# Hybrid decoder layer on eight cores: weight requests moved ahead, waits carried by instructions, and a new written-out order

## The chip, the cores and the metric

The kernel runs on one Trainium2 chip, on all 8 cores, in one launch. Each core computes one of the 8 batch elements and never talks to the others. The time is device microseconds of the slowest core. A core has five instruction queues: TensorE (PE in the profile), VectorE (DVE), ScalarE (ACT), GpSimd (POOL) and SyncE (SP, which here only issues DMAs). Each queue runs its own instructions strictly in the order of the program, and semaphores are all that ties one queue to another.

## The reference

Per core the input is `x` of 2048 tokens by 1024. What is computed:

```python
h = rmsnorm(x, norm_in_w)
proj = h @ w_in                      # 1024 -> 8208 columns
qkv = silu(causal_conv4(proj[q,k,v]))   # 8 heads x 128
q = l2norm(q) * 128**-0.5; k = l2norm(k)
beta = sigmoid(b); g = -exp(A_log) * softplus(a + dt_bias)
# chunks of 64 tokens (the kernel takes 128): solve (I + A) [u w] = rhs,
# A lower triangular; then a scan over chunks with a 128 x 128 state per head
o = rmsnorm(gated_delta_rule(q, k, v, g, beta)) * silu(z)
y_c = B * (causal_conv3(C * h_c) + b) * silu(z_c)   # 8 channel groups x 128
return rmsnorm(x + concat(o, y_c) @ w_out, final_norm_w)
```

## The kernel before

**Stages.** The opening norms 16 tiles of 128 tokens and turns them into `hT` (TensorE transposes against an identity). Then come 32 *units*, `n = 4 * head + block`, each for one head and 512 tokens; beside head unit n runs block m = n of the gated convolution branch. Last, 16 output tiles t of 32 matmuls each (`out`, L857) over `wo`.

**One unit on TensorE** has 146 matmuls: four projections of 8 (`wh`, names Pk, Pq, Pv at L679 and Z at L707), four of 8 for the convolution branch (`wc`, c0 to c3, L843), three tap convolutions (L692, Ck first), transposes and Gram products of k, the inverse of the triangular matrix (L755, first product named Q, which reads `UV`), the scan over four chunks (L800 to L818) and the norm product N. The units are pipelined: the inverse of unit n stands mostly in unit n+1 and n+2, its scan in n+3.

**The way to Q** crosses four queues. VectorE masks the Gram matrix into `Xf`; SP stores it to `scr_x` and loads its 16 x 16 diagonal blocks as `Xb`; GpSimd inverts them by 15 pairs of small steps that depend on each other (the *solve*, L572 to L584, result `UVb`); SP stores that to `scr_uv` and loads it as `UVc`; VectorE spreads it over the diagonal of `UV` (L1190); TensorE's Q waits for it.

**Weights.** `wh` and `wc` are single buffers of four quarters each (k, q, v, z and the four of the convolution branch). A head lasts four units, so that in each unit n = 4 * head - 1 (here called a *boundary*) all eight quarters are used for the last time and requested anew for the next head, by GpSimd, each behind a wait for the last matmul that reads it (`weights`, `group_weights`, L511 and L515). In the same unit GpSimd also builds the taps of the next head (`taps`, L521, 12 small operations). There are seven boundaries: units 3, 7, ... 27. GpSimd also multiplies the convolution branch's result into `mc` (L627), which SP stores.

**The order** on every queue is written out by hand: each piece of work is a generator that yields a nominal time before it issues, and `play` always advances the one with the lowest time. The numbers ahead of the program (`T = 21.92` per unit, `PROJ`, `SOLVE`, `WEIGHTS`, ...) are only used to sort; nothing waits for them. `bank_table` gives out PSUM banks by the same numbers.

**Waits.** Before the change every `wait_ge` is an instruction of its own, ahead of the operation that needs it. `Count.wait` does the same for an engine that waits for its own last result, as in every step of the solve.

Of the kernel before, what the change touches and what calls it, by code (L numbers as in the profile page):

```python
# [25 lines left out]
CONV = {"k": 6.55, "q": 6.57, "v": 16.89}
Z_AT = 12.91
BLOCK = (2.96, 10.32, 14.51, 18.73)
STEP, TAP = 0.34, 0.37
TURN_K, GRAM, TURN_V = 10.1, 11.22, 29.84  # L30
WINDOW, DECAY = 26.44, 21.19
SUB = 0.3
# [2 lines left out]
INV = {"Q": 47.37, "QT": 48.06, "Q2": 52.77, "QU": 53.38, "Q2T": 56.45, "Q2W": 59.19, "Q4T": 59.47, "Q4W": 61.26}
KEYS_AT, SCAN, TILE = 64.03, 66.06, 5.5
NORM_AT, ROOT_AT, OUT_AT = 86.91, 88.84, 92.25
C_COPY, C_MUL, C_TAPS, C_GATE, C_SILU, C_MIX = 4.94, 5.97, 7.22, 6.29, 2.48, 18.43
Q_SQUARE, O_SQUARE, O_GATE = 11.41, -7.22, 6.85
P_COPY, C_SILU_K, C_SILU_Q, C_SILU_V, Z_SILU = 0.11, 0.38, -40.45, 2.36, 0.42  # L40
K_SCALE, G_DIAG, G_NORM, G_MASK, G_MASK2, V_SCALE = 4.59, -8.03, 1.94, -28.9, -11.23, 2.29
W_ROW, X_OUT, X_IN, X_OFF, UV_OUT, UV_IN, ROWS = -10.96, 17.46, 20.91, 20.54, 16.92, -6.63, 19.18
I_COPY, I_SUM, WK_COPY = 1.1, 1.01, 0.95
IJ, GJ = 0.17, 0.2
Y_AT, KY_AT, QS_AT, S_AT, WV_AT = 0.19, 2.25, 2.52, 3.96, -0.54
TAIL, ZERO, U_SPLIT = 10.36, -8.48, -5.77
STORE = -0.63
# [1291 lines left out]
```

## Time and profile before

| what | value |
|---|---|
| median of 3 runs | 1005.25 us (1003.5 to 1005.92) |
| the profiled execution's own time | 1009.17 us |
| its span on the slowest core (core 3) | 1007.6 us |
| spans of the eight cores | 971.6 to 1007.6 us |
| TensorE busy | 901.8 us, 89% |
| VectorE, ScalarE, GpSimd busy | 60%, 56%, 51% |
| mean granted TensorE clock of core 3 | 0.975 |

The profiled execution took 1.6 us more than its span and 3.9 us more than the median. A busy TensorE in this profile need not be at its peak, since matmuls overlap and their ends are modelled; what can be relied on is the spacing of their starts and the idle time with what ended it. In a bracket at a row's end stand the idle time of that engine just before it and what released it.

### The profile page before, as it was taken

What the parts mean: (1) busy time and instruction counts of PE and PEld (TensorE: products, weight loads), DVE (VectorE), ACT (ScalarE), POOL (GpSimd) and SP (SyncE); (2) the same over time, 40 slices, a digit from 0 to 9 for tenths busy, and PEclk for the clock granted to TensorE, in tenths of its full rate; (3) what the DMA queues carried; (4) which work ended last, traced back from release to release, by engine and by line L of the source; (5) the groups of instructions that cost most, each with busy time, mean ns of one, the idle gap of its engine ahead of it and who ended that gap; (6) DMA issues with size and microseconds to landing.
All of it is one profiled execution on the core that took longest, in us unless ns stands there. A gap on an engine that the chain in (4) does not pass through costs nothing.

```text
span 1007.6 us, 22965 instructions; the slowest of 8 cores (971.6 to 1007.6 us)
## 1 busy us (share of the span) xinstructions
PE 901.8 (89%) x5445; PEld 625.2 (62%) x5445; DVE 607.9 (60%) x1478; ACT 564.1 (56%) x1088; POOL 512.6 (51%) x1370
## 2 busy tenths in 40 slices
...
DMA packets 114400, 88.01 MB, mean 87 GB/s; under 512 B 73280, under 2 KB 90464, under 8 KB 114272
## 3 DMA queue, kind: packets, MB, share of 16 engines
...
q0 software_dynamic: 12368, 21.01, 13.4%
...
## 4 chain that ended last, share of the span: by engine, by line
PE 67%; DMA 14%; issue 6%; DVE 6%; POOL 5%; ACT 2%; SPq 1%; DVEq 0%; POOLq 0%; ACTq 0%
PE p_pb L843 16%; PE p_pb L679 14%; PE p_pb L857 11%; PE p_pb L692 7%; PE p_pb L755 7%; DMA s_UVc<-scr_uv 4%; PE p_pb L707 3%; DMA s_xt<-x 3%; DMA s_wc<-wsg 3%; DMA scr_uv<-s_UVb 2%; POOL s_tw L577 2%; POOL s_UVb L580 2%; PE p_pb L743 1%; ACT s_junk L871 1%; DMA s_Xb<-scr_x 1%
## 5 line engine op out<-in xcount | busy, mean ns | idle before, releaser
L843 PE MATMUL p_pb<-s_hT,s_wc 128*128 128x512 bf16 x1024 | 356.1, 392 | 6.0 <-DMA s_wc<-wsg 6.0
L679 PE MATMUL p_pb<-s_hT,s_wh 128*128 128x512 bf16 x768 | 248.7, 395 | 7.4 <-DMA s_wh<-wsg 7.4
L577 POOL TENSOR_TENSOR s_tw<-s_Xb,s_UVb 32x15 f32<-32x15 f32 (+7 forms) x480 | 148.9, 310 | 141.6 <-DMA s_Xb<-scr_x 81.6
L580 POOL TENSOR_TENSOR s_UVb<-s_UVb,s_tw 32x15 f32<-32x15 f32 (+7 forms) x480 | 154.7, 322 | 70.0 <-POOL s_tw L577 2.1
L843 PEld LDWEIGHTS p_pb<-s_hT,s_wc 128*128 128x128 bf16 x1024 | 92.2, 98 | 69.7 <-issue 19.6
L1217 DVE SCALAR_TENSOR_TENSOR s_S<-s_S,s_egl,p_pb 128x128 fp32r<-128x128 f32 x128 | 43.8, 342 | 134.6 <-PE p_pb L810 134.2
L857 PE MATMUL p_pb<-s_wo,s_ml 128*128 128x512 bf16 x512 | 120.2, 385 | 2.9 <-DMA s_ml<-scr_mix 2.9
L679 PEld LDWEIGHTS p_pb<-s_hT,s_wh 128*128 128x128 bf16 x768 | 71.0, 99 | 77.0 <-issue 31.6
L707 PE MATMUL p_pb<-s_hT,s_wh 128*128 128x512 bf16 x256 | 88.3, 386 | 0.0
L1010 ACT ACTIVATE s_yv<-p_pb,s_pk 128x128 fp32r<-128x128 f32 x128 | 47.9, 374 | 61.0 <-PE p_pb L805 57.4
L857 PEld LDWEIGHTS p_pb<-s_wo,s_ml 128*128 128x128 bf16 x512 | 46.7, 99 | 56.0 <-issue 5.7
L643 PE MATMUL p_pb<-s_identb,s_hb 128*128 128x128 bf16 x128 | 16.2, 305 | 53.2 <-DVE s_hT L1069 28.6
L755 PE MATMUL p_pb<-s_Xoff,s_UV 128*128 128x128 f32 x128 | 45.0, 441 | 20.4 <-DVE s_UV L1190 20.4
L1256 DVE SCALAR_TENSOR_TENSOR s_acc<-s_xp,s_cw,s_acc 128x512 f32<-128x512 f32 x64 | 57.3, 895 | 3.9 <-DVE s_acc L1251 0.5
L1190 DVE TENSOR_TENSOR s_UV<-s_UVc,s_diagm 128x512 fp32r<-128x512 f32 x64 | 42.5, 705 | 28.1 <-DMA s_UVc<-scr_uv 28.0
L1013 ACT ACTIVATE s_o<-p_pb 128x512 fp32r<-128x512 f32 x32 | 19.2, 599 | 69.3 <-PE p_pb L818 69.3
L692 PE MATMUL p_pb<-s_xpv,s_dgv 128*128 128x512 f32 x128 | 57.1, 481 | 0.0
L1205 DVE TENSOR_TENSOR s_W<-s_W,p_pb 128x512 fp32r<-128x512 f32 x64 | 43.6, 682 | 21.1 <-PE p_pb L755 21.1
L565 POOL TENSOR_TENSOR s_Xoff<-s_Xf,s_offm 128x512 fp32r<-128x512 f32 x32 | 42.2, 1319 | 25.6 <-DVE s_AQ L1151 25.5
L992 ACT CAST s_Q<-p_pb 128x512 fp32r<-128x512 f32 x64 | 37.2, 581 | 30.8 <-PE p_pb L755 30.8
L810 PE MATMUL p_pb<-s_yv,s_Ks 128*128 128x128 f32 x128 | 52.4, 410 | 1.8 <-ACT s_yv L1010 1.8
L947 ACT ACTIVATE s_zs<-p_pb 128x512 bf16<-128x512 f32 x32 | 19.1, 598 | 60.3 <-PE p_pb L707 60.3
...
## 6 DMA issues: line engine op xcount, KB each, us to landing
...
```

Source lines behind the costliest of these rows:

```text
L577: own.up(pool.tensor_tensor(out=tw[:, 0:i, i:16], in0=x[:, 0:i, i:i + 1].to_broadcast([32, i, 16 - i]), in1=u[:, i:i + 1, i:16].to_broadca ...
L580: own.up(pool.tensor_tensor(out=u[:, 0:i, i:16], in0=u[:, 0:i, i:16], in1=tw[:, 0:i, i:16], op=ALU.subtract))
L679: i = pe.matmul(bank(key)[:, :], lhsT=wh[:, "qkv".index(s), c, :], rhs=hT[:, c, blk(tb)], start=(c == 0), stop=(c == 7))
L692: i = pe.matmul(bank(key)[:, :], lhsT=dg[s][:, j, :], rhs=xp[s][:, j:j + 512], start=(j == 0), stop=(j == 3))
L707: i = pe.matmul(bank(key)[:, :], lhsT=wh[:, 3, c, :], rhs=hT[:, c, blk(tb)], start=(c == 0), stop=(c == 7))
L755: i = pe.matmul(bank((name, n))[:, tok(j)], lhsT=left[:, j, :], rhs=right[:, j, :], start=True, stop=True)
L810: pe.matmul(PB[b][:, 0:128], lhsT=Ks[r][:, j, :], rhs=yv[j % 2][:], start=True, stop=True).then_inc(full[b], 1)
L843: i = pe.matmul(bank(key)[:, :], lhsT=wc[:, col, ch, :], rhs=hT[:, ch, blk(tb)], start=(ch == 0), stop=(ch == 7))
L857: i = pe.matmul(bank(key)[:, :], lhsT=ml[t % 4][:, g, :], rhs=wo[g // 4][:, g % 4, half * 512:(half + 1) * 512], start=(g == 0), stop=(g = ...
L1010: act.mul(out=yv[j % 2][:], in_=PB[b][:, 0:128], mul=pk[:, 4 * r + j:4 * r + j + 1]).then_inc(read[b], 1)
L1217: dve.scalar_tensor_tensor(out=Sst[(t + 1) % 2][:], in0=Sst[t % 2][:].bitcast(F32), scalar=egl[:, hd, t:t + 1], in1=PB[b][:, 0:128], op0=A ...
L1256: taps_done.up(dve.scalar_tensor_tensor(out=acc3[a][:], in0=xp3[:, j:j + 512], scalar=cw[:, j * 8 + c:j * 8 + c + 1], in1=acc3[a][:], op0= ...
```

## The change

It has three parts.

1. **Weight quarters are requested earlier in GpSimd's program.** `WEIGHTS`, the nominal time between the last matmul on a quarter and its request, goes from 14.34 to 0.1. The wait ahead of each request stays.
2. **A wait is carried by the operation behind it.** A new class `Fused` wraps the VectorE, ScalarE and GpSimd engines: `wait_ge` only remembers its condition; a second `wait_ge` issues the first as before; the next operation carries the remembered one in itself. A DMA request still gets its wait as an instruction. TensorE and SP aren't wrapped. In the built program the stand-alone waits fall from 1418 to 224 on GpSimd, from 1682 to 696 on ScalarE and from 1810 to 798 on VectorE.
3. **All numbers of the order change**, so that the rows below move. Every engine's operations stay the same in kind and count.

```diff
-T = 21.92
-PROJ = {"k": -0.64, "q": 2.12, "v": 7.6}
...
-SOLVE, BACK, DECAYED, SPREAD = 33.97, 25.19, 48.26, 46.68
-WEIGHTS = 14.34
...
+SOLVE, BACK, DECAYED, SPREAD = 24.21, 24.18, 46.84, 41.46
+WEIGHTS = 0.1
...
+class Fused:
+
+
+    def __init__(self, engine):
+        self.engine = engine
+        self.held = None
+
+    def wait_ge(self, semaphore, value):
+        if self.held:
+            self.engine.wait_ge(*self.held)
+        self.held = (semaphore, value)
+
+    def issued(self, instruction):
+        if self.held:
+            instruction._wait_ge(*self.held)
+            self.held = None
+        return instruction
+
+    def dma_start(self, **operands):
+        if self.held:
+            self.engine.wait_ge(*self.held)
+            self.held = None
+        return self.engine.dma_start(**operands)
+
+    def activation(self, **operands):
+        return self.issued(self.engine.activation(**operands))
...
-        def _(pool):
+        def _(pool_engine):
+            pool = Fused(pool_engine)
             own = Count(own_pool)
...
-        def _(act):
+        def _(act_engine):
+            act = Fused(act_engine)
             own = Count(own_act)
...
-        def _(dve):
+        def _(dve_engine):
+            dve = Fused(dve_engine)
             own = Count(own_dve)
```

**GpSimd at a boundary (unit 11), before, where unit 10's solve ends.** `s_wh<-wsg` and `s_wc<-wsg` are weight requests, the first here being k's and the second q's; `[waits ...]` are the semaphores waited for; `bN_full` means that TensorE filled bank N.

```order
L511 DMA s_wh<-wsg 128x1024 [waits b1_full]
L577 TENSOR_TENSOR s_tw<-s_Xb0,s_UVb0 32x15 [waits own_pool]
L580 TENSOR_TENSOR s_UVb0<-s_UVb0,s_tw 32x15 [waits own_pool]
L584 COPY s_UVb0<-s_UVb0 32x16x16 [waits own_pool]
L533 MEMSET s_xpk 128x3 [waits b1_full]
L521 TENSOR_SCALAR s_dgk<-s_ident,s_cqw 128x128 x4
L533 MEMSET s_xpq 128x3 [waits b4_full]
L521 TENSOR_SCALAR s_dgq<-s_ident,s_cqw 128x128 x4
L511 DMA s_wh<-wsg 128x1024 [waits b0_full]
L515 DMA s_wc<-wsg 128x1024 [waits b2_full]
L565 TENSOR_TENSOR s_Xoff<-s_Xf,s_offm 128x512 [waits b2_read,b1_read,b3_full]
```

The request for k stood ahead of the last pair of steps, all others behind the solve (those for v, z and two of `wc` follow these rows, the last of `wc` stood inside the next solve). The product into `mc` stood inside the solve, ten steps before its end:

```order
L577 TENSOR_TENSOR s_tw<-s_Xb0,s_UVb0 32x6x10 [waits own_pool]
L580 TENSOR_TENSOR s_UVb0<-s_UVb0,s_tw 32x6x10 [waits own_pool]
L627 TENSOR_TENSOR s_mc0<-s_acc30,s_szc 128x512 [waits b4_read,b0_read,mc_out0]
L577 TENSOR_TENSOR s_tw<-s_Xb0,s_UVb0 32x5x11 [waits own_pool]
L580 TENSOR_TENSOR s_UVb0<-s_UVb0,s_tw 32x5x11 [waits own_pool]
```

These five rows are from the middle of that solve.

**GpSimd at the same boundary, after, where unit 10's solve begins.** The line numbers are those of the wrapper's methods. The first `s_wh` is k's, the second q's.

```order
L165 CAST s_xpv<-s_xpv 128x3 [waits b0_full]
L153 DMA s_wh<-wsg 128x1024 [waits b2_full]
L165 COPY s_UVb0<-s_id16 32x16x16 [waits uv_out]
L171 TENSOR_TENSOR s_tw<-s_Xb0,s_UVb0 32x15 [waits xb_in0,own_pool]
L171 TENSOR_TENSOR s_UVb0<-s_UVb0,s_tw 32x15 [waits own_pool]
L153 DMA s_wh<-wsg 128x1024 [waits b1_full]
L171 TENSOR_TENSOR s_tw<-s_Xb0,s_UVb0 32x14x2 [waits own_pool]
```

The request for k now stands ahead of the solve and that for q behind its first pair of steps; one of `wc` and that for v follow further on inside it.

**GpSimd at the same boundary, after, where that solve ends.**

```order
L165 COPY s_UVb0<-s_UVb0 32x16x16 [waits own_pool]
L180 MEMSET s_xpk 128x3 [waits b4_full]
L168 TENSOR_SCALAR s_dgk<-s_ident,s_cqw 128x128 x4
L180 MEMSET s_xpq 128x3 [waits b0_full]
L168 TENSOR_SCALAR s_dgq<-s_ident,s_cqw 128x128 x4
L153 DMA s_wc<-wsg 128x1024 [waits b2_full]
L171 TENSOR_TENSOR s_Xoff<-s_Xf,s_offm 128x512 [waits b1_read,b3_read,b2_full]
L171 TENSOR_TENSOR s_mc0<-s_acc30,s_szc 128x512 [waits b3_read,b4_read,mc_out0]
L153 DMA s_wh<-wsg 128x1024 [waits b0_full]
L153 DMA s_wc<-wsg 128x1024 [waits b1_full]
L153 DMA s_wc<-wsg 128x1024 [waits b3_full]
```

The product into `mc` now stands behind the taps and `Xoff`, and the requests for z and the last two of `wc` directly behind it.

**SP in that unit, before.** `s_Xb` is the load for the next solve, `s_UVc` that for the spread.

```order
L440 DMA scr_uv<-s_UVb0 32x512 [waits uvb_ok]
L446 DMA s_UVc<-scr_uv 128x4x32 [waits uv_out,uv_ok]
L437 DMA s_Xb1<-scr_x 32x16x16 [waits uvb_ok,x_out]
L453 DMA scr_mix<-s_mo0 128x4x128 [waits mix_ok]
L421 DMA s_Grow1<-scr_g 128x512 [waits ec_ok]
L461 DMA scr_mix<-s_mc1 128x4x128 [waits mixc_ok]
L431 DMA scr_x<-s_Xf 128x4x128 [waits b1_read,b0_read]
```

**SP there, after.**

```order
L492 DMA scr_uv<-s_UVb0 32x512 [waits uvb_ok]
L498 DMA s_UVc<-scr_uv 128x4x32 [waits uv_out,uv_ok]
L513 DMA scr_mix<-s_mc0 128x4x128 [waits mixc_ok]
L489 DMA s_Xb1<-scr_x 32x16x16 [waits uvb_ok,x_out]
L473 DMA s_Grow1<-scr_g 128x512 [waits ec_ok]
L505 DMA scr_mix<-s_mo0 128x4x128 [waits mix_ok]
L483 DMA scr_x<-s_Xf 128x4x128 [waits b2_read,b1_read]
```

The store of `mc`, which waits for GpSimd's product (`mixc_ok`), moved from behind `Xb`'s load to ahead of it.

**GpSimd in the last unit, before:** the end of unit 30's solve, the requests for the last two quarters of the output weights, and the start of unit 31's solve.

```order
L584 COPY s_UVb0<-s_UVb0 32x16x16 [waits own_pool]
L611 DMA s_wo2<-wout 128x4x1024 [waits b2_full,b1_full,b3_full,b4_full]
L611 DMA s_wo3<-wout 128x4x1024 [waits b2_full,b4_full,b1_full]
L565 TENSOR_TENSOR s_Xoff<-s_Xf,s_offm 128x512 [waits b0_read,b2_read,b3_full]
L572 COPY s_UVb1<-s_id16 32x16x16 [waits uv_out]
L577 TENSOR_TENSOR s_tw<-s_Xb1,s_UVb1 32x15 [waits xb_in1,own_pool]
```

**The same place, after.**

```order
L165 COPY s_UVb0<-s_UVb0 32x16x16 [waits own_pool]
L171 TENSOR_TENSOR s_Xoff<-s_Xf,s_offm 128x512 [waits b1_read,b3_read,b2_full]
L171 TENSOR_TENSOR s_mc0<-s_acc30,s_szc 128x512 [waits b3_read,b4_read,mc_out0]
L153 DMA s_wo2<-wout 128x4x1024 [waits b2_full,b1_full,b0_full]
L153 DMA s_wo3<-wout 128x4x1024 [waits b4_full,b0_full]
L165 COPY s_UVb1<-s_id16 32x16x16 [waits uv_out]
L171 TENSOR_TENSOR s_tw<-s_Xb1,s_UVb1 32x15 [waits xb_in1,own_pool]
```

The two requests moved from ahead of `Xoff` to behind it and behind the product into `mc`.

## Rows read from the trace of the kernel before

**Rows 1.** Window of a boundary, core 3: busy us by engine, clock, DMA share.
```profile
352.80:374.70 21.90, 15.31 (x79) 10.04 (x78) 8.95 (x17) 10.99 (x21) 14.65 (x38) 0.84 0.80 126
```

**Rows 2.** Waits of PE over the span: us in total, times, longest.
```profile
PE p_pb L755 <- DVE s_UV L1190: 20.4, 6, 9.8
PE p_pb L679 <- DMA s_wh<-wsg: 7.4, 3, 2.8
PE p_pb L843 <- DMA s_wc<-wsg: 6.0, 4, 4.6
```

**Rows 3.** Timeline of PE: start us, us, instruction; k's tap convolutions and three more.
```profile
142.35 1.15 PE L692 MATMUL p_pb<-s_xpk,s_dgk 128*128 128x512 f32 x4
...
339.98 1.15 PE L692 MATMUL p_pb<-s_xpk,s_dgk 128*128 128x512 f32 x4
...
366.59 0.59 PE L843 MATMUL p_pb<-s_hT,s_wc 128*128 128x512 bf16 x1 [4.61 <-DMA s_wc<-wsg]
...
372.07 1.15 PE L692 MATMUL p_pb<-s_xpk,s_dgk 128*128 128x512 f32 x4
...
395.42 1.16 PE L692 MATMUL p_pb<-s_xpk,s_dgk 128*128 128x512 f32 x4
...
413.25 1.68 PE L679 MATMUL p_pb<-s_hT,s_wh 128*128 128x512 bf16 x7
...
837.85 1.16 PE L692 MATMUL p_pb<-s_xpk,s_dgk 128*128 128x512 f32 x4
```

**Rows 4.** Timeline of SP, DVE and POOL at boundary 11.
```profile
356.37 0.36 SPq L446 DMA_DIRECT2D s_UVc<-scr_uv  x1
356.88 0.39 SPq L437 DMA_DIRECT2D s_Xb<-scr_x  x1
...
364.80 1.29 DVE L1190 TENSOR_TENSOR s_UV<-s_UVc,s_diagm 128x512 fp32r<-128x512 f32 x2 [5.22 <-DMA s_UVc<-scr_uv]
...
367.33 0.29 POOL L577 TENSOR_TENSOR s_tw<-s_Xb,s_UVb 32x15 f32<-32x15 f32 x1 [4.95 <-DMA s_Xb<-scr_x]
```

**Rows 5.** Timeline of POOL: unit 16's solve, first step to last copy.
```profile
489.50 0.21 POOL L577 TENSOR_TENSOR s_tw<-s_Xb,s_UVb 32x15 f32<-32x15 f32 x1 [3.19 <-DMA s_Xb<-scr_x]
...
498.12 0.32 POOL L580 TENSOR_TENSOR s_UVb<-s_UVb,s_tw 32x63 f32<-32x63 f32 x1
498.58 0.29 POOL L577 TENSOR_TENSOR s_tw<-s_Xb,s_UVb 32x60 f32<-32x60 f32 x1
...
499.29 1.27 POOL L627 TENSOR_TENSOR s_mc<-s_acc,s_szc 128x512 bf16<-128x512 f32 x1
...
504.44 0.61 POOL L584 COPY s_UVb<-s_UVb 32x256 f32<-32x256 f32 x1
```

**Rows 6.** Timeline of POOL: q's four taps and its weight request, boundary 11.
```profile
354.13 1.83 POOL L521 TENSOR_SCALAR s_dgq<-s_ident,s_cqw 128x128 fp32r<-128x128 f32 x4
355.92 0.60 POOL L511 DMA_DIRECT2D s_wh<-wsg  x1
```

**Rows 7.** Timeline of SP and POOL in an ordinary unit (12).
```profile
383.62 0.46 SPq L440 DMA_DIRECT2D scr_uv<-s_UVb  x1
...
385.96 0.36 SPq L446 DMA_DIRECT2D s_UVc<-scr_uv  x1
...
389.48 0.21 POOL L577 TENSOR_TENSOR s_tw<-s_Xb,s_UVb 32x15 f32<-32x15 f32 x1 [2.10 <-DMA s_Xb<-scr_x]
```

**Rows 8.** Timeline of POOL, SP, PE and DVE in the last unit.
```profile
849.34 0.83 POOL L611 DMA_DIRECT2D s_wo<-wout  x1 [1.90 <-PE p_pb L707]
...
851.84 0.36 SPq L446 DMA_DIRECT2D s_UVc<-scr_uv  x1
...
866.89 1.09 PE L755 MATMUL p_pb<-s_Xoff,s_UV 128*128 128x128 f32 x4 [9.85 <-DVE s_UV L1190]
...
868.02 0.71 DVE L1231 TENSOR_TENSOR s_mo<-s_og,s_rt 128x512 bf16<-128x512 f32 x1
...
878.62 1.86 PE L857 MATMUL p_pb<-s_wo,s_ml 128*128 128x512 bf16 x4 [2.86 <-DMA s_ml<-scr_mix]
```

More of the change, by code:

```diff
@@ L24 @@
 T = 21.92
-PROJ = {"k": -0.64, "q": 2.12, "v": 7.6}
[L26 to L32, printed above, removed]
-SOLVE, BACK, DECAYED, SPREAD = 33.97, 25.19, 48.26, 46.68
-WEIGHTS = 14.34
[L35 to L47, printed above, removed]
+PROJ = {"k": -1.16, "q": 1.24, "v": 6.84}
+CONV = {"k": 6.47, "q": 6.83, "v": 17.01}
+Z_AT = 13.04
+BLOCK = (2.15, 10.48, 14.98, 18.01)
+STEP, TAP = 0.25, 0.27
+TURN_K, GRAM, TURN_V = 10.07, 10.92, 29.64
+WINDOW, DECAY = 25.76, 23.39
+SUB = 0.59
+SOLVE, BACK, DECAYED, SPREAD = 24.21, 24.18, 46.84, 41.46
+WEIGHTS = 0.1
+INV = {"Q": 45.43, "QT": 46.9, "Q2": 52.31, "QU": 52.99, "Q2T": 55.44, "Q2W": 58.37, "Q4T": 59.63, "Q4W": 61.49}
+KEYS_AT, SCAN, TILE = 64.1, 65.85, 5.47
+NORM_AT, ROOT_AT, OUT_AT = 87.72, 89.92, 93.78
+C_COPY, C_MUL, C_TAPS, C_GATE, C_SILU, C_MIX = 5.61, 7.86, 5.71, 5.85, 3.74, 18.93
+Q_SQUARE, O_SQUARE, O_GATE = 15.77, -3.63, -0.11
+P_COPY, C_SILU_K, C_SILU_Q, C_SILU_V, Z_SILU = 0.78, 2.08, 1.04, 0.16, -0.46
+K_SCALE, G_DIAG, G_NORM, G_MASK, G_MASK2, V_SCALE = 2.28, -7.34, -14.26, -21.95, -14.37, -0.09
+W_ROW, X_OUT, X_IN, X_OFF, UV_OUT, UV_IN, ROWS = 0.71, 12.52, 21.56, 15.0, 13.94, -8.56, -0.94
+I_COPY, I_SUM, WK_COPY = 1.86, 0.87, -0.74
+IJ, GJ = 0.21, 0.01
+Y_AT, KY_AT, QS_AT, S_AT, WV_AT = 1.27, 2.3, 2.66, 2.64, -0.98
+TAIL, ZERO, U_SPLIT = 4.49, 2.49, -0.16
+STORE = 0.54
 OUT = NU * T + 14.0
-OUT_T = 5.5
+OUT_T = 6.16
 def play(*streams):
```

16 lines of the change are left out of this document (added).

## The prediction, made before the changed kernel was run

> **What bounds the kernel now.** I read the busy shares first: TensorE 89%, no other engine above 60%. So the question is where TensorE idles, and the timeline of its queue says so by unit. I take as a unit's start the first tap convolution of k. From 372.07 to 395.42 a unit lasts 23.35 us, without idle time [rows 3]; most of the 28 units from 142.35 to 837.85 do the same. But those 28 took 695.5 us together, and 28 of 23.34 would be 653.5: **42 us are lost**, nearly all in the seven boundary units and the start of the next. Unit 11 shows it: 339.98 to 372.07 is 32.1 us, 8.7 too long, of which 6.6 are idle. At 366.59 a matmul had waited 4.61 us for `wc` [rows 3]. The window of that stretch has TensorE busy 15.3 of 21.9 us, a mean granted clock of 0.84 and DMA busy 80% [rows 1]. In the list of waits weights cost 7.4 and 6.0 us, but the largest is `UV`, 20.4 us in six waits [rows 2], half of it one wait in the last unit [rows 8].
>
> So a boundary has two things late at once, and both come from eight weight requests in a few us. In unit 11 `UVc`'s load was issued at 356.37 and `Xb`'s at 356.88; the spread could begin at 364.80 and the next solve at 367.33, so they took 8.4 and 10.4 us [rows 4]. In unit 12, with no weights in flight, the same `Xb` load was issued 0.5 us behind `UVc`'s at 385.96 and the solve began at 389.48: 3.0 us [rows 7]. Whoever brings the weights in time uncovers the chain through `Xb`, the solve, `UVc` and Q right behind them.
>
> **Change, part 1: the weights.** With the new order each quarter is asked for at its last use or, where GpSimd is late, when GpSimd comes to it. By the steps below the eight requests of a boundary stand at about -4, -1, 2, 9, 17, 20, 20.5 and 21 us from the unit's start, and TensorE needs the quarters again at 16 to 37 us, each some 12 to 20 us behind its request. `wc`'s late arrival in unit 11 was 10 us behind the request. The weight waits, 13.4 us, go.
>
> **Part 2: what GpSimd's new place costs.** All times now are from the start of a boundary unit, with TensorE unstalled at 23.35 us a unit.
> - *k's request blocks.* It stands ahead of the solve. k's eighth matmul is the fifth of the run of seven at 413.25, spaced 0.215, so the bank is full near 414.4, 19.0 into the unit [rows 3]. That is -4.35. Then 0.6 for the request [rows 6] and 0.5 for the copy: the solve starts at -3.2. In unit 12 it started at 389.48, 17.4 in, which would be -5.95 [rows 3, 7]. So 2.8 us late. What queues behind this wait on GpSimd is the whole solve, and behind that SP's `scr_uv` and `UVc`.
> - *q's request blocks again.* It stands behind the first pair of steps. q's last matmul, by the matmuls ahead of it in the new order, fills its bank near -1; GpSimd is there at -2. 1.0 us lost, and three requests inside the solve cost 1.75.
> - *The solve itself.* In unit 16 it took 489.50 to 505.05, 15.55 us, with the product into `mc` (1.27, of which 1.1 show) in it [rows 5]. Without: 14.45. It ends at -3.2 + 14.45 + 1.0 + 1.75 = 14.0.
> - *Carried waits.* The step at 498.58 started 0.46 us behind one that lasted 0.32 [rows 5]: 0.14 from the end of a step to the start of the one that needs it. The trace has no carried wait on these engines. The saving lies between 0 and the whole 0.14, 0 to 4.2 us over 30 steps; since part of the gap is the result's own way, I take a third, 1.5 us. The solve ends at 12.5. On ScalarE and VectorE I count nothing: they idle under TensorE's pitch, which is the cover. The same gaps in the opening are worth 0 to 2 us; I take 0.
> - *Was it worth it for this Q?* From the solve's end: 0.15 to the store, 2.3 to `UVc`'s request [rows 7], as long again to land, half of 1.29 for the spread [rows 4], 0.3 to TensorE: 5.7. That is 18.2; the new order has Q 1.4 us earlier than before, at 19.3. On time by 1.
> - *The next `Xb`.* SP now puts the store of `mc` ahead of it, and GpSimd puts that product behind 4.0 us of taps (the four of q alone are 1.83 [rows 6], k's the same), a request, `Xoff` and itself (0.6 + 1.3 + 1.3). So 12.5 + 7.1 = 19.6, and `Xb` is requested at 20.2. In unit 11 it was 16.9 [rows 3, 4]. z's and two more requests leave at the same moment. Its landing is bounded by 3.0 (unit 12) and 10.4 us (unit 11). Three requests stand beside and behind it instead of five, so I take 7.5: 27.7.
> - *Solve and Q.* 27.7 + 12.95 + 5.7 = 46.35. TensorE comes to Q at 23.35 + 19.3 = 42.65. **Stall 3.7 us.** In unit 11 the loss was 2.1 us over the idle time, at the low clock; for a shorter stall I take 1.5. Loss per boundary 5.2, seven times 36, against 42: **-6 us**.
>
> A rule of the Trainium skill, page "DMA: Bandwidth & Descriptors", section "Queues, rings and completion order", bears on the landing: each DMA engine goes round the queues it has work for, a packet at a time, so that many tiny pieces take turns with the big ones of the weights. By it `Xb` stays slow as long as any weights flow, which is unit 11's 10.4 us, whatever their number; the sum would then be that of rival B. By the row alone 7.5 is my middle.
>
> **Part 3: the tail.** In unit 31 the request for `wo` left at 849.34 and `UVc`'s at 851.84, 14.0 into the unit. TensorE then sat 9.85 us to 866.89 for `UV`; VectorE's `mo` stood behind the spread at 868.02, and the first output matmul waited for what is stored from it until 878.62 [rows 8]. In the new order both `wo` requests stand behind `Xoff` and the product, 2.6 us, so that the first leaves near 14.0, when `UVc`'s does. Landing between 2.3 and 13 us; the first leaves no stall, the second leaves things as they are. I take 5 us: the spread comes 8 us sooner. But `mo` then has its norm to wait for, and its store and reload run under the `wo` traffic. From 868.02 to 878.62 is 10.6; I take 2 more: output starts 6 us sooner. **-6 us**, bounds 0 and -8.
>
> **TensorE's own rate.** The matmuls are the same; their order differs slightly. I count 0.
>
> **Sum.** -6 - 6 = -12: the profiled execution's own 1009.17 would become 997.2. The median shown is 3.9 lower, so 1005.25 - 12 = **993 us**.
>
> **The rivals.**
> - *A, the chain gets in.* If `Xb` lands in 4 us, or carried waits give 3 us a solve (they count twice, once in the end of the first solve, once in the second), the stall is 3.7 - 3.5 or 3.7 - 3.0: nearly nothing. Then 42 us of losses fall to a few: 1005 - 38 - 8 = 959. For it: in unit 12 `Xb` took 3.0 us. Against it: all weights in flight beside it.
> - *B, slower.* `Xb` lands in 10.4 us as in unit 11, all else as in the sum: stall 6.6, at the low clock 8.7 lost, seven times 61, 19 more than now; less 6 at the tail: 1018. It decides from a landing of 8.3 us, where a boundary loses what it does now, or 9.2 with the tail's gain. The trace speaks for it with one landing, but with more requests behind it.
> - *C, the tail stays.* `wo` still overtakes `UVc`: 999.
> - *D, nothing to measure.* Carried waits save nothing and `Xb` takes 6.0: the solve ends at 14.0, `Xb` is requested at 21.7 and there at 27.7, and the solve (14.45) and the 5.7 bring `UV` at 47.85, a stall of 5.2. At 1.7 more for the clock seven boundaries lose 48, 6 more than now, which the tail's 6 pays: 1005, and 3 either way with the landing half a us longer or shorter.
>
> Behind the sum's third of the gap stands also what the skill says: "Perfetto Trace Analysis", section "DVE / Act Engine Instruction", has an instruction with a wait decoded and sitting in a wait queue, while a stand-alone wait holds the sequencer itself. By that the saving is the decoding alone, never the whole gap; no trace here shows its size, and rival A's second way would be out.
>
> **How the numbers follow.** Forecast (984 to 1002) 0.44, A 0.22, B 0.12, C 0.10, D 0.12. A measurement of this kernel tells about 0.3%, 3 us, from no change. Faster: forecast, A and C, 0.76; within 3 us, most of D, 0.10; slower, B and the rest, 0.14. The range goes from just under A to just above D, 957 to 1010; the likeliest case alone is 984 to 1002.
>
> **What would show it.** Right: no wait of TensorE for `wh` or `wc`; GpSimd waiting for a projection of TensorE ahead of k's and q's requests; `Xb` requested some 20 us into a boundary unit and 6 to 9 us on its way; a stall for `UV` of 2 to 5 us one unit behind each boundary; ordinary units still 23.3 us; the step gap in the solve near 0.09; `wo` requested beside `UVc` in unit 31 and the output starting about 35 us into it. Wrong: waits for `UV` gone (A), or at 6 us and more (B); a new idle time in ordinary units, which I price at zero because every bank that TensorE waits for is emptied by about the same margin in the new order; weights that come late after all.

## The result: 0.4% faster, a third of the forecast

| | before | after |
|---|---|---|
| median of 8 runs | 1005.73 us | 1002.14 us |
| median of 7 of them (see below) | 1005.55 us | 1001.89 us |
| ratio of the two, 95% interval | | 0.9959, 0.994 to 0.9977 |
| span of the profiled execution, slowest core | 1007.6 us | 1000.8 us |
| spans of the eight cores | 971.6 to 1007.6 us | 974.7 to 1000.8 us |
| TensorE busy | 901.8 us | 902.4 us |

In one of each kernel's eight runs, and in some runs of the experiments, the cores of one die ran at a lower clock; ratios, and the medians of the experiments, leave such slow runs out. By the ratio the change gains 4.1 us, where 12 were forecast. The time lies inside the range given, at the upper edge of the likeliest case's own, but that is luck: the gain is a third of the forecast, and its terms didn't come out as they were put.

The trace of after has 1000.8 us on core 0. From the timeline of TensorE, the starts of k's first tap convolution again, which answer to [rows 3]:

```profile
341.07 1.15 PE L745 MATMUL p_pb<-s_xpk,s_dgk 128*128 128x512 f32 x4
...
371.92 1.15 PE L745 MATMUL p_pb<-s_xpk,s_dgk 128*128 128x512 f32 x4
...
395.64 1.14 PE L745 MATMUL p_pb<-s_xpk,s_dgk 128*128 128x512 f32 x4
...
419.28 1.15 PE L745 MATMUL p_pb<-s_xpk,s_dgk 128*128 128x512 f32 x4
...
835.71 1.15 PE L745 MATMUL p_pb<-s_xpk,s_dgk 128*128 128x512 f32 x4
```

Two things are wrong for the forecast. Boundary unit 11 still takes 30.85 us (32.1 before), and the two units behind it take 23.72 and 23.64 where they took 23.35 and 23.34.

The waits of TensorE over the span (us in total, times, longest), which answer to [rows 2]:

```profile
PE p_pb L808 <- DVE s_W L171: 19.0, 16, 4.5
PE p_pb L808 <- DVE s_UV L171: 10.0, 4, 4.5
PE p_pb L808 <- ACT s_szc L156: 3.8, 4, 1.0
PE p_pb L910 <- DMA s_ml<-scr_mix: 3.5, 1, 3.5
```

No row names `wh` or `wc` any more: the 13.4 us are gone. `UV` is down from 20.4 to 10.0. In their place stand two waits that the prediction doesn't have: for `W`, a running sum of VectorE's, and for `szc`, which ScalarE writes. The first was in the list before too, but small:

```profile
PE p_pb L755 <- DVE s_W L1205: 4.4, 6, 1.2
```

One core is a small sample: before, the slowest core lost 42 us in its 28 units, the fastest 16. So from here on I take means over all eight cores of the profiled execution, each pitch (from one unit's start to the next one's) from the same starts. "Next" is the unit right behind a boundary, "ordinary" the other two of four. The last row goes to TensorE's last matmul.

| mean of 8 cores, us | before | after | forecast of the change |
|---|---|---|---|
| start of unit 3 | 141.5 | 138.0 | 0 |
| ordinary unit (14) | 23.36 | 23.56 | 0 |
| boundary unit (7) | 26.50 | 24.88 | |
| next unit (7) | 24.18 | 25.75 | |
| units 3 to 30 together | 681.8 | 684.2 | -6 |
| last unit and output | 159.3 | 158.9 | -6 |

The boundary units gain 11 us, the next ones lose 11, the ordinary ones 3. What is left of the gain comes from the opening, which the prediction put at nothing, and on the slowest core from the last stretch.

Unit 11 of core 0, which the rows below show, is an extreme case of a boundary unit (30.85 us, the mean is 24.88). The same kind of delay is commoner one unit later, as the counts below show.

### The profile page after: what moved, and what is told of

It is laid out like the page before. It is cut to its first block, busy times and chain, and to the rows that moved or that the text cites. A ratio compares the mean times of both kernels' runs of the same rounds, so it can differ in the third digit from the quotient of the medians.

```text
span 1000.8 us, 19773 instructions; the slowest of 8 cores (974.7 to 1000.8 us)
## 1 busy us (share of the span) xinstructions
PE 902.4 (90%) x5445; PEld 615.2 (61%) x5445; DVE 637.2 (64%) x1478; ACT 555.9 (56%) x1088; POOL 504.6 (50%) x1370
## 3 DMA queue, kind: packets, MB, share of 16 engines
q1 hardware_dynamic: 101904, 65.53, 24.5%
q0 software_dynamic: 12368, 21.01, 13.4%
## 4 chain that ended last, share of the span: by engine, by line
PE 64%; DVE 11%; POOL 8%; DMA 6%; issue 5%; SPq 3%; ACT 2%; DVEq 0%; POOLq 0%
PE p_pb L732 15%; PE p_pb L896 13%; PE p_pb L910 11%; PE p_pb L808 7%; PE p_pb L745 6%; PE p_pb L760 3%; DVE s_acc L168 2%; DVE s_Xf L174 2%; POOL s_UVb L171 2%; SPq L458 2%; POOL s_tw L171 2%; DMA s_UVc<-scr_uv 2%; ACT s_junk L156 1%; DMA scr_uv<-s_UVb 1%; PE p_pb L774 1%
## 5 line engine op out<-in xcount | busy, mean ns | idle before, releaser
L896 PE MATMUL p_pb<-s_hT,s_wc 128*128 128x512 bf16 x1024 | 324.0, 390 | 0.2 <-DVE s_acc L171 0.2
L732 PE MATMUL p_pb<-s_hT,s_wh 128*128 128x512 bf16 x768 | 241.6, 399 | 0.0
L171 POOL TENSOR_TENSOR s_tw<-s_Xb,s_UVb 32x15 f32<-32x15 f32 (+7 forms) x480 | 141.2, 294 | 118.9 <-DMA s_Xb<-scr_x 84.7
L171 POOL TENSOR_TENSOR s_UVb<-s_UVb,s_tw 32x15 f32<-32x15 f32 (+7 forms) x480 | 145.6, 303 | 37.6
L896 PEld LDWEIGHTS p_pb<-s_hT,s_wc 128*128 128x128 bf16 x1024 | 90.0, 98 | 68.8 <-issue 2.4
L171 DVE TENSOR_TENSOR s_Vs<-p_pb,s_sk 128x512 fp32r<-128x512 f32 x32 | 22.1, 692 | 145.2 <-PE p_pb L796 145.2
L760 PE MATMUL p_pb<-s_hT,s_wh 128*128 128x512 bf16 x256 | 71.6, 386 | 0.0
L174 DVE SCALAR_TENSOR_TENSOR s_acc<-s_xp,s_cw,s_acc 128x512 f32<-128x512 f32 x64 | 53.9, 842 | 2.3
L171 DVE TENSOR_TENSOR s_UV<-s_UVc,s_diagm 128x512 fp32r<-128x512 f32 x64 | 46.5, 768 | 12.8 <-DMA s_UVc<-scr_uv 12.5
L808 PE MATMUL p_pb<-s_Xoff,s_UV 128*128 128x128 f32 x128 | 41.4, 413 | 13.8 <-DVE s_UV L171 10.0
L168 DVE TENSOR_SCALAR s_acc<-s_xp,s_cw,s_cb 128x512 f32<-128x512 f32 x32 | 51.0, 1593 | 3.3
```

The costliest lines, as they stand in the source:

```text
L168: return self.issued(self.engine.tensor_scalar(**operands))
L171: return self.issued(self.engine.tensor_tensor(**operands))
L174: return self.issued(self.engine.scalar_tensor_tensor(**operands))
L732: i = pe.matmul(bank(key)[:, :], lhsT=wh[:, "qkv".index(s), c, :], rhs=hT[:, c, blk(tb)], start=(c == 0), stop=(c == 7))
L760: i = pe.matmul(bank(key)[:, :], lhsT=wh[:, 3, c, :], rhs=hT[:, c, blk(tb)], start=(c == 0), stop=(c == 7))
L808: i = pe.matmul(bank((name, n))[:, tok(j)], lhsT=left[:, j, :], rhs=right[:, j, :], start=True, stop=True)
```

## What stands in the trace of after

**GpSimd at boundary 11** (timeline, core 0):

```profile
337.33 0.61 POOL L153 DMA_DIRECT2D s_wh<-wsg  x1 [3.04 <-PE p_pb L732]
...
338.45 0.21 POOL L171 TENSOR_TENSOR s_tw<-s_Xb,s_UVb 32x15 f32<-32x15 f32 x1
...
340.44 0.57 POOL L153 DMA_DIRECT2D s_wh<-wsg  x1 [0.93 <-PE p_pb L732]
...
345.32 0.30 POOL L171 TENSOR_TENSOR s_tw<-s_Xb,s_UVb 32x63 f32<-32x63 f32 x1
345.69 0.31 POOL L171 TENSOR_TENSOR s_UVb<-s_UVb,s_tw 32x63 f32<-32x63 f32 x1
...
352.38 0.63 POOL L165 COPY s_UVb<-s_UVb 32x256 f32<-32x256 f32 x1
352.96 0.09 POOL L180 MEMSET s_xpk<- 128x3 f32 x1
353.04 1.41 POOL L168 TENSOR_SCALAR s_dgk<-s_ident,s_cqw 128x128 fp32r<-128x128 f32 x4
...
354.48 1.40 POOL L168 TENSOR_SCALAR s_dgq<-s_ident,s_cqw 128x128 fp32r<-128x128 f32 x4
355.83 0.60 POOL L153 DMA_DIRECT2D s_wc<-wsg  x1
356.45 1.28 POOL L171 TENSOR_TENSOR s_Xoff<-s_Xf,s_offm 128x512 fp32r<-128x512 f32 x1
357.69 1.26 POOL L171 TENSOR_TENSOR s_mc<-s_acc,s_szc 128x512 bf16<-128x512 f32 x1
358.89 0.59 POOL L153 DMA_DIRECT2D s_wh<-wsg  x1
```

The request for k blocks 3.04 us and the solve starts 2.6 us ahead of the unit (forecast 3.2); q's blocks 0.93 (forecast 1.0). From one step's end to the next step's start it is 0.07 us, where 0.14 stood in [rows 5]. The solve ends 11.9 us into the unit (forecast 12.5), and then GpSimd has no gap for seven us: copy, taps, request, `Xoff`, product, requests.

**VectorE beside it**, and TensorE waiting for it:

```profile
352.69 0.69 DVE L171 TENSOR_TENSOR s_xp<-p_pb,s_Csb 128x512 f32<-128x512 f32 x1
353.48 5.76 DVE L168 TENSOR_SCALAR s_acc<-s_xp,s_cw,s_cb 128x512 f32<-128x512 f32 x1
359.28 1.54 DVE L174 SCALAR_TENSOR_TENSOR s_acc<-s_xp,s_cw,s_acc 128x512 f32<-128x512 f32 x2
360.73 0.68 DVE L171 TENSOR_TENSOR s_W<-s_W,p_pb 128x512 fp32r<-128x512 f32 x1
```
```profile
361.66 0.87 PE L808 MATMUL p_pb<-s_W,s_Kc 128*128 128x128 f32 x3 [4.45 <-DVE s_W L171]
```

The first tap of `acc` took 5.76 us instead of 0.55. It ends right behind the product on GpSimd. The sum into `W` stands behind the three taps, and TensorE behind that sum. The same collision without the solve, in **ordinary unit 13**, VectorE and GpSimd:

```profile
408.07 1.38 DVE L168 TENSOR_SCALAR s_acc<-s_xp,s_cw,s_cb 128x512 f32<-128x512 f32 x1
409.49 1.68 DVE L174 SCALAR_TENSOR_TENSOR s_acc<-s_xp,s_cw,s_acc 128x512 f32<-128x512 f32 x2
411.09 0.67 DVE L171 TENSOR_TENSOR s_W<-s_W,p_pb 128x512 fp32r<-128x512 f32 x1
```
```profile
412.01 0.52 PE L808 MATMUL p_pb<-s_W,s_Kc 128*128 128x128 f32 x3 [0.20 <-DVE s_W L171]
```
```profile
406.64 1.28 POOL L171 TENSOR_TENSOR s_Xoff<-s_Xf,s_offm 128x512 fp32r<-128x512 f32 x1 [4.50 <-DVE s_AQ L171]
407.88 1.29 POOL L171 TENSOR_TENSOR s_mc<-s_acc,s_szc 128x512 bf16<-128x512 f32 x1
```

and for comparison unit 13 of the kernel before, VectorE:

```profile
407.78 0.55 DVE L1251 TENSOR_SCALAR s_acc<-s_xp,s_cw,s_cb 128x512 f32<-128x512 f32 x1
408.43 0.75 DVE L1256 SCALAR_TENSOR_TENSOR s_acc<-s_xp,s_cw,s_acc 128x512 f32<-128x512 f32 x1
409.70 0.69 DVE L1205 TENSOR_TENSOR s_W<-s_W,p_pb 128x512 fp32r<-128x512 f32 x1 [0.52 <-PE p_pb L755]
410.30 0.75 DVE L1256 SCALAR_TENSOR_TENSOR s_acc<-s_xp,s_cw,s_acc 128x512 f32<-128x512 f32 x1
```

Two things differ: the product in GpSimd's queue directly behind `Xoff` where the taps run, so that a tap of 0.55 takes 1.38; and the sum into `W`, which stood between the second and third tap and waited 0.52 us for TensorE, so had slack. Now it stands behind all three, and TensorE waits 0.20 us for it.

Such collisions aren't new. The three taps together are busy 3.3 us in the mean boundary unit of the kernel before, 2.9 in the next and 2.2 in an ordinary one; in the changed kernel 2.5, 4.0 and 3.0. In 22 of its 56 next units, and in 3 of 56 boundary units, one tap takes over 3 us.

Two operations of VectorE are hit: the `TENSOR_SCALAR` from SBUF to SBUF, and the one with two SBUF operands. In unit 4, one behind a boundary, the first took its 0.55 us and the pair of the second kind 4.49, beside GpSimd's copy, `Xoff` and product:

```profile
178.23 4.49 DVE L174 SCALAR_TENSOR_TENSOR s_acc<-s_xp,s_cw,s_acc 128x512 f32<-128x512 f32 x2
```
```profile
178.33 1.13 POOL L165 COPY s_UVb<-s_UVb 32x256 f32<-32x256 f32 x1
...
179.69 1.26 POOL L171 TENSOR_TENSOR s_Xoff<-s_Xf,s_offm 128x512 fp32r<-128x512 f32 x1
180.91 1.25 POOL L171 TENSOR_TENSOR s_mc<-s_acc,s_szc 128x512 bf16<-128x512 f32 x1
```

The Trainium skill, page "SBUF — State Buffer", section "Who interferes with whom", says that VectorE and GpSimd share a pair of ports; a VectorE operation in a mode that uses both ports and one of GpSimd's exclude each other for a whole instruction, and a VectorE operation with two SBUF inputs contends with a GpSimd operation that reads SBUF. The 1.38 us beside one product of 1.29 agree with that, and so do the two kinds of operation that are hit. The 5.76 us reach further than one instruction: the tap ends only behind the product, some ten operations of GpSimd without a gap after its start. There page and measurement differ, and the measurement stands.

**The second wait, for `szc`,** starts on GpSimd too. Boundary 15, ScalarE and TensorE:

```profile
462.31 0.60 ACT L156 ACTIVATE s_szc<-p_pb 128x512 f32<-128x512 f32 x1 [2.12 <-POOL s_mc L171]
```
```profile
463.05 0.30 PE L808 MATMUL p_pb<-s_Xoff,s_UV 128*128 128x128 f32 x1 [0.94 <-ACT s_szc L156]
```

`szc` is a single buffer. The product into `mc` reads it, and in a boundary unit now stands behind the taps; so ScalarE's silu (the row into `szc`) waits 2.12 us, the bank that it empties comes free late, and Q needs that bank. 50 of the 56 boundary units have this wait, 0.95 us each.

## The experiments

Ratios are to the kernel before on the same chip. The columns on units are means over eight cores, as above; the tail is the last unit and the output.

| kernel | median us | ratio (95%) | ordinary | boundary | next | units 3 to 30 | tail |
|---|---|---|---|---|---|---|---|
| changed kernel | 1001.9 | 0.9959 (0.994 to 0.9977) | 23.56 | 24.88 | 25.75 | 684.2 | 158.9 |
| 4: old order, carried waits | 1012.4 | 1.0081 (1.0055 to 1.0106) | 23.33 | 29.27 | 23.42 | 695.5 | 159.6 |
| 3: new order, none carried | 1039.5 | 1.0338 (1.0309 to 1.0367) | 24.15 | 27.03 | 27.21 | 717.8 | 161.6 |
| 2: GpSimd's not carried | 1020.7 | 1.0156 (1.0102 to 1.021) | 23.72 | 27.34 | 26.29 | 707.5 | 159.1 |
| 10: late requests | 1016.8 | 1.0123 (1.0088 to 1.0158) | 23.55 | 26.86 | 26.43 | 702.7 | 160.4 |
| 1: other form of first tap | 1003.6 | 0.9984 (0.9964 to 1.0005) | 23.77 | 24.78 | 26.38 | 691.0 | 160.2 |
| 5: product early | 982.9 | 0.9783 (0.9756 to 0.981) | 23.26 | 25.01 | 23.45 | 664.9 | 163.5 |
| 6: `W` ahead of third tap | 981.7 | 0.9774 (0.9751 to 0.9796) | 23.19 | 24.60 | 24.52 | 668.6 | 160.5 |
| 7: 5 and 6 | 981.3 | 0.9769 (0.9747 to 0.9792) | 23.27 | 25.04 | 23.37 | 664.7 | 163.3 |
| 8: `Xb` ahead of `mc`'s store | 984.8 | 0.9797 (0.9761 to 0.9832) | 23.55 | 24.48 | 23.94 | 668.6 | 160.9 |
| 9: 7, `UVc` ahead of it | 975.4 | 0.9694 (0.9662 to 0.9725) | 23.31 | 24.20 | 23.26 | 658.5 | 165.7 |
| 11: 9 with late requests | 1019.7 | 1.0175 (1.0124 to 1.0226) | 23.30 | 28.36 | 25.98 | 706.5 | 162.6 |
| 12: 9, last unit as changed | 971.4 | 0.9652 (0.9617 to 0.9688) | 23.23 | 24.23 | 23.23 | 657.5 | 161.6 |
| 13: 12, `wo` later | 973.0 | 0.9662 (0.9623 to 0.9702) | 23.24 | 24.20 | 23.23 | 657.3 | 163.6 |

**1. The first tap in another form.**

```diff
-taps_done.up(dve.tensor_scalar(out=acc3[a][:], in0=xp3[:, 2:514], scalar1=cw[...], scalar2=cb[:, c:c + 1], ...))
+taps_done.up(dve.scalar_tensor_tensor(out=acc3[a][:], in0=xp3[:, 2:514], scalar=cw[...], in1=cb[:, c:c + 1].to_broadcast([128, 512]), ...))
```


> The changed kernel with one operation of the convolution branch issued in another form: the first tap of acc on VectorE as a scalar_tensor_tensor with the bias column spread over 512, instead of a tensor_scalar. Same arithmetic. Port theory (while GpSimd's operations follow each other without a gap, VectorE's tensor_scalar from SBUF to SBUF cannot start): the operation, which took 1.38 us in an ordinary unit and up to 5.76 us at a boundary, takes 0.7 to 0.9 everywhere; ordinary units go from 23.58 back to 23.35 us, the units behind a boundary from 25 to 26 down to 23.5, and the kernel from 1002 to 984 to 990. Rival (what is late behind a boundary is the chain Xb, solve, UVc, as the prediction had it): the units behind a boundary stay above 25 us and the time within 3 us of 1002.

Missed: nothing gained. The three taps together were busy 3.17 us in an ordinary unit, 2.95 in the changed kernel, 2.16 before. The new form has two operands in SBUF, and such operations are hit as well (unit 4 above). So this run refutes the narrow form of the theory, that the fast form alone is shut out, and leaves open whether a collision is what costs.

**2 and 3. Carried waits taken back**, on GpSimd alone (the diff), and on all three engines in the same way.

```diff
-        def _(pool_engine):
-            pool = Fused(pool_engine)
+        def _(pool):
```


> The changed kernel with GpSimd's waits as instructions of their own again; ScalarE and VectorE keep theirs carried. Port theory: GpSimd's gaps come back, the first tap of acc falls to 0.55 to 0.9 us in ordinary units and ordinary units to 23.35; the solve is 2 to 3 us longer, so that TensorE's wait for UV in a boundary unit, 0.95 now, grows to 2.5 to 4: 997 to 1004 in all. Rival (carried waits on ScalarE or VectorE, or the new order itself, make ordinary units longer): ordinary units stay at 23.58.

> The new order and the early weight requests alone, with no carried wait on any engine. Port theory: as with GpSimd's waits alone taken back, ordinary units 23.35, first tap 0.55 to 0.9, wait for UV in the boundary unit 2.5 to 4.5 us, 998 to 1006. Rival (the new order is what lengthens ordinary units): they stay at 23.58.

Both missed: they are slower than the range I gave by 17 and 33 us. Without GpSimd's carried waits the solve that ends in a boundary unit takes 16.85 us, with them 14.55, and the one behind it 13.70 and 11.40: 2.3 us or 0.08 for each of 30 steps, where the sum had 1.5. The three taps of an ordinary unit stay at 3.0 to 3.1 us either way, so it isn't the closed gap that makes the ordinary collision; it is the place of the product. TensorE's wait for `szc`, where there is one, grows from 0.95 to 2.64 us, since the solve, and with it the product behind it, ends 2.35 us later in a boundary unit (14.28 for 11.93). Taking them back on ScalarE and VectorE too costs 18 us more (ratio 1.0156 to 1.0338), and lengthens ordinary units from 23.72 to 24.15, with 0.70 us of waiting for `W` in each. That fits a chain through VectorE that has no slack in this order, so that each wait on it counts; no run separates ScalarE's share from VectorE's.

**4. Carried waits in the old order:** the kernel before with `Fused` around the same three engines.

> The kernel before with the carried waits alone; order and weight requests as before. Port theory: the first tap of acc stands at the same place beside GpSimd's work (12.45 us into the unit), so it grows from 0.55 to above 1 us in those units where GpSimd is in its solve or its taps there; the solve shortens by 2 to 3 us; weights still come late, 13 us of waits. 1000 to 1006. Rival (carried waits cost nothing and save in the solve): faster than before by 5 us or more with the first tap unchanged.

Missed, as was its rival: 0.8% slower than before. The waits of TensorE in its trace:

```profile
PE p_pb L808 <- DVE s_UV L171: 43.3, 7, 10.9
```

Waits for weights are nearly gone (0.05 us per boundary unit, 0.90 before), and Q stands there for `UV` instead, 4.3 us per boundary unit against 0.9. The solve ends 8.5 us into a boundary unit instead of 10.9, and seven of the eight weight requests leave 3 to 5 us sooner, which fits weights that are now in time. But `UVc` is now requested beside them, at 16.0 us instead of 15.0, and until the spread it takes 8.0 us instead of 6.2; for `Xb` it is 8.8 to the solve instead of 8.2. So the prediction's sentence that weights in time uncover the way to Q behind them holds in this order, though by `UVc` in the boundary unit itself, and not as in rival B by `Xb` one unit later. The mean granted clock of a boundary unit (1 is 2.4 GHz) falls from 0.976 to 0.933, and the unit gets 2.8 us longer for 2.2 us more of idle time. The first tap didn't grow in ordinary units: all three are busy 2.04 us, as the product stands inside the solve there.

So each half alone makes the kernel slower, by 0.8% and 3.4%, and both together make it 0.4% faster.

**10 and 11. The early requests taken back**, in the changed kernel, and in the best order that I had by then.

```diff
-WEIGHTS = 0.1
+WEIGHTS = 14.34
```


> The changed kernel with WEIGHTS = 14.34 as before: the eight requests of a boundary stand later, the solve has only two of them in it. It says what the early requests alone are worth. If early requests do what the prediction took from them: waits of TensorE for wh and wc of 1 to 2 us a boundary are back and the time is 1006 to 1015. If the new order and carried waits alone would have brought the weights in time (in the run with carried waits on the old order they were, 0.05 us a boundary): 996 to 1004, the solve of the boundary 2 us shorter.

> As the run with both moves and UVc requested first, with WEIGHTS = 14.34 as before. The same question with the collision gone, so that nothing on VectorE hides the answer: 3 to 10 us slower than that run if the early requests matter, within 3 us if not.

```profile
PE p_pb L732 <- DMA s_wh<-wsg: 18.5, 7, 5.1
...
PE p_pb L896 <- DMA s_wc<-wsg: 9.5, 12, 2.2
```

The weights are late again (rows of run 10), and the time lies just above the 1006 to 1015 that I gave. The early requests are worth 1.6% in the changed kernel and 4.8% in run 9: 44 us, where I expected 3 to 10. In run 11 a boundary has both late: weights 1.0 us, `UV` 2.5 us, and `wc` another 1.8 in the next unit.

**5 to 7. The product early, the sum ahead of the third tap, both.**

```diff
-C_COPY, C_MUL, C_TAPS, C_GATE, C_SILU, C_MIX = 5.61, 7.86, 5.71, 5.85, 3.74, 18.93
+C_COPY, C_MUL, C_TAPS, C_GATE, C_SILU, C_MIX = 5.61, 7.86, 5.71, 5.85, 3.74, 15.8
```


> The changed kernel with one number of the order changed, so that GpSimd's product into mc stands directly behind the solve (ahead of the taps and of Xoff) and SP's store of it ahead of the store of UVb. Collision theory (the product and Xoff run back to back just where VectorE has its taps of acc, which read two operands from SBUF or use its fast form; and at a boundary the late product keeps ScalarE from emptying the bank that Q needs): the taps' busy time falls from 3.0 to 2.1 us in ordinary units, those units go from 23.57 to 23.35; the wait of TensorE for szc in boundary units, 0.85 us each, goes; Xb is requested at about 15 instead of 20 us; boundary and next unit together go from 50.6 to 47.3 to 48.5: 976 to 986 in all. Rival (what is late is the chain Xb, solve, UVc): the pair stays above 49.5 us, with TensorE waiting for UV, 994 to 1002.

```diff
-                    yield T * m + BLOCK[1] + C_TAPS + 0.8 * (2 - j)
+                    yield T * m + BLOCK[1] + C_TAPS + (0.8, 2.42)[1 - j]
```


> The changed kernel with VectorE's third tap of acc moved behind the last sum into W, which TensorE waits for, as it stood in the kernel before; GpSimd unchanged. Collision theory: the collision stays but no longer reaches TensorE in full: ordinary units 23.35, the units behind a boundary 0.8 to 1.2 us shorter, the boundary units unchanged at 24.9 for their wait for szc: 988 to 996. Rival (W is late for a reason other than the taps ahead of it): unchanged, 999 to 1005.

> Both moves, of the product into mc and of the third tap. Collision theory: with the collision gone the place of the third tap hardly matters, so no more than 3 us below the run with the product alone: 974 to 985. Rival (two separate losses): the gains add, both effects visible.

Either alone takes 2% off. With the product early, the first tap in an ordinary unit of run 5:

```profile
414.24 0.55 DVE L168 TENSOR_SCALAR s_acc<-s_xp,s_cw,s_cb 128x512 f32<-128x512 f32 x1
414.82 1.54 DVE L174 SCALAR_TENSOR_TENSOR s_acc<-s_xp,s_cw,s_acc 128x512 f32<-128x512 f32 x2
416.55 0.69 DVE L171 TENSOR_TENSOR s_W<-s_W,p_pb 128x512 fp32r<-128x512 f32 x1 [0.19 <-PE p_pb L808]
```

0.55 again, the sum into `W` waits for TensorE and not the other way round, and the wait for `szc` is gone. The next units fall from 25.75 to 23.45. Only the boundary units keep 25.0: TensorE waits 1.0 us for `UV`, since the store of `mc` now stands ahead of the store of `UVb` on SP. In run 6 the collision stays (`1.38` in the row below; the three taps are busy 3.1 us in a boundary unit, 4.3 in the next, 2.9 in an ordinary one, much as in the changed kernel), but in ordinary units it no longer reaches TensorE: they take 23.19, the next units 24.5.

```profile
417.81 1.38 DVE L168 TENSOR_SCALAR s_acc<-s_xp,s_cw,s_cb 128x512 f32<-128x512 f32 x1
419.22 0.75 DVE L174 SCALAR_TENSOR_TENSOR s_acc<-s_xp,s_cw,s_acc 128x512 f32<-128x512 f32 x1
420.12 0.69 DVE L171 TENSOR_TENSOR s_W<-s_W,p_pb 128x512 fp32r<-128x512 f32 x1
```

Run 6 gained more than expected (988 to 996): all three kinds of unit fell further than I had put them, the boundary units too, whose wait for `szc` fell from 0.85 to 0.25 us, for a reason that stays open. Run 7 is what two cures for one loss look like: no more than either alone.

**8. `Xb` requested ahead of the store of `mc`**, nothing moved on GpSimd or VectorE.

```diff
-                yield T * m + BLOCK[3] + C_MIX + 1.6 + STORE
+                yield T * m + BLOCK[3] + C_MIX + 1.6 + (6.0 if m < 29 else STORE)
```


> The changed kernel with SP's store of mc moved behind the request of Xb, up to unit 28; GpSimd and VectorE unchanged. It tells the late request of Xb from the collision on VectorE. If the late solve of the next unit is what brings GpSimd's unbroken work beside VectorE's taps there, Xb is requested at about 15 instead of 20 us into a boundary unit, the next unit falls from 25.75 to about 24.2 and the time to 990 to 996; the boundary unit keeps its 24.9 (wait for szc) and ordinary units 23.57. If the product beside the taps does it whenever it comes, the next unit stays above 25 us and the time at 999 to 1003.

The order moves up to unit 28 only; with the stores of `mc` and of `mo` both moved in all units, the queues would wait for each other in a circle, so that version has no time. The next unit falls from 25.75 to 23.94, as in the first of the two cases, and the time by more than that case had; ordinary units and the wait for `szc` (0.93) stay. So the late `Xb` does cost, but not as forecast, through a Q that waits for `UV`: it makes the next solve late, and that puts GpSimd's copy, `Xoff` and product beside VectorE's taps (4.1 us from the first one's start to the last one's end in the next unit; 3.25 here).

**9. Run 7 with `UVc` requested ahead of the store of `mc`.**

```diff
-                yield T * m + BLOCK[3] + C_MIX + 1.6 + STORE
+                yield T * m + BLOCK[3] + C_MIX + 1.6 + (3.67 if m < 29 else STORE)
```


> Both moves (product into mc directly behind the solve, third tap behind the last sum into W), and SP's store of mc back behind the request of UVc, so that UVc is asked for 1.3 us sooner. In the run with both moves TensorE still waited 1.04 us for UV in every boundary unit and 9.9 us in the last. If that was the store standing ahead of UVb's, the boundary wait goes (the unit from 25.04 to 24.0) and the tail shortens by 3 to 6 us: 968 to 977. Rival (UV is late there because of the weight transfers, whatever the place of the request): 979 to 985.

As expected at the boundary: 25.04 to 24.20, wait for `UV` 1.04 to 0.43. The tail went the other way, 163.3 to 165.7 where I expected 3 to 6 us less, with 12.3 us of waiting for `UV` in the last unit.

**12 and 13. The last unit.** Run 12 is run 9 with the product (below) and its store left where the changed kernel has them from unit 30 on; run 13 is run 12 with the last two requests for `wo` later.

```diff
-                yield T * m + BLOCK[3] + C_MIX
+                yield T * m + BLOCK[3] + (C_MIX if m < 30 else 18.93)
```


> The run with both moves and UVc requested first, but with the product into mc and its store in the last unit where the changed kernel has them. Moved ahead in the last unit, the product put Xoff and with it UVc's request behind the requests for wo, and TensorE waited 12.3 us for UV there instead of 1.8. If which of the two requests leaves first decides, that wait falls to 1 to 2 us, the wait for what the output reads grows by 3 to 5, and the time falls by 4 to 7 us from 975.4: 968 to 972. Rival (the wait moves on in full to the reload of the mixed rows, as most of it did in the changed kernel): within 2 us of 975.

```diff
-                yield ... T * (NU - 1) + (Z_AT + 8 * STEP, CONV["v"] + 4 * TAP)[q4 - 2] + 1.2
+                yield ... T * (NU - 1) + (24.3, 24.9)[q4 - 2]
```


> As the run before it, with the last two requests for wo moved from behind the product to behind the first pair of steps of the last solve. If the traffic of wo is what makes UVc, the store of mo and the reload of the mixed rows slow in the last unit, the output starts 2 to 5 us sooner (33 to 36 us into the last unit instead of 36 to 38) and the time falls 2 to 4 us more: 965 to 970. Rival (wo itself then comes late for the first output tile): TensorE waits for wo, no gain or a loss.

Run 12: the wait for `UV` falls from 12.3 to 2.9 us, the wait for the mixed rows (`ml`) rises from 4.1 to 9.3, the tail shortens by 4.1. Its time falls by 4 us into the range given, but the intervals of runs 9 and 12 overlap. Run 13 missed: `UV` 0.5 us, but `ml` 13.3, the tail is 2.0 longer, and nothing is gained:

```profile
PE p_pb L910 <- DMA s_ml<-scr_mix: 13.9, 2, 13.4
```

The traffic of `wo` stands in somebody's way wherever it is put. The two waits together are 9.7 us before, 9.1 in the changed kernel, 16.4 in run 9, 12.2 and 13.8 here. Run 12 is the best version, with run 13 inside its interval: 3.5% faster than before.

## Why the prediction was wrong, step by step

- **Weights: right.** The requests stand at -3.7, -0.6, 1.4, 8.1, 15.9, 19.3, 19.9 and 20.4 us, waits for them are gone, and run 10 shows that in the new order the early requests do it. In the old order carried waits alone nearly do (run 4).
- **The chain through `Xb`: right in its places, its stall wrong.** Requested at 20.0 us (forecast 20.2), 6.5 us until the solve starts (7.5), then a solve of 11.4 (12.95, with 2.3 for the carried waits where I took 1.5). Both smaller terms go one way, and the stall of 3.7 us for `UV` is 0.1 us in the mean next unit. So the chain got in, as in rival A at 959 us, but its time didn't come: a boundary and its next unit together lose 3.95 us to two of 23.34, where they lost 4.00.
- **The step that failed** is the price of nothing for what the new order does to VectorE. It stands in the part on carried waits: "On ScalarE and VectorE I count nothing: they idle under TensorE's pitch, which is the cover", with the list's "every bank that TensorE waits for is emptied by about the same margin". VectorE's share of busy time says nothing about one chain on it, and `W` stood in the list of waits before with 4.4 us. The sum into it waited 0.52 us for TensorE in an ordinary unit before, so had slack, and was moved behind a tap; that slack is gone, and the delay beside GpSimd now reaches TensorE: 0.3 us of each ordinary unit (23.56 against 23.26 in run 5), and 1.5 us of waiting for `W` in each next unit. A next unit loses more than it waits: its mean granted clock is 0.980, and below that in 18 of 56 (1.00 in run 5 and in run 8). Run 5 takes away most of the collision, run 6 leaves it and takes the sum out from behind the last tap, run 8 keeps the late solve from bringing it about in the next unit; each of the three versions is 2.0 to 2.3% faster than before, where the changed kernel is 0.4%.
- **The product into `mc`:** I costed its new place only by what queues behind it on GpSimd and SP. Who waits for the buffer that it reads was not asked: ScalarE's silu, its bank, Q. That is 0.85 us of each boundary unit, 6 us in all; run 5 takes it away.
- **TensorE's rate: "I count 0"** was nearly right of the order alone: without stalls an ordinary unit takes 23.19 us in run 6, 0.17 less than before.
- **Tail:** the wait for `UV` fell by 5 us (6.9 to 1.8 in the mean, 9.8 to 4.5 from slowest core to slowest), where the spread was to come 8 us sooner, and what I gave as 2 us of loss to the traffic of `wo` was 4.4. Of the 6 us the mean core gains 0.4, the slowest 4.5.
- **The losses of before** were taken from the slowest core's 42 us. The mean core lost 28, so there was a third less to win.
- **The opening** gained 3.5 us. I gave 0 to 2 and took 0. Carried waits are most of it: the new order without them starts unit 3 at 140.9 (run 3), with them at 138.0, and in the old order they gave 5.1 (141.5 to 136.4). Versions that differ only behind the opening scatter between 137.0 and 139.9.

Open: which of VectorE and GpSimd goes first. The same pair of places costs VectorE 5.76 us in unit 11 and 0.69 in unit 15, where GpSimd's taps take 2.17 and 1.80 instead of 1.41 and 1.40. Long cases are few (3 of 56 boundary units), and no run fixes the phase.
